# Key and query weights requested between the adaLN chunks, adaLN steps spread over six units, six PSUM banks for key units

## The chip, the cores and the metric

The program runs on all 8 NeuronCores of one Trainium2 chip. Each core has a matrix engine (PE), a vector engine (DVE), an activation engine (ACT), a general engine (POOL) and a sync engine (SP) that here only issues transfers; 16 DMA engines per core move data between HBM and the on-chip memory. Cores 0 to 3 are one die, cores 4 to 7 the other. The metric is the device time of the slowest core in microseconds (us). Three runs of the kernel before took 475.51, 476.68 and 476.87 us; the median is 476.68 us.

## The reference

One layer for two request groups, a prompt of 1024 tokens and a sample of 64 tokens on a past of 512. Both go through the same weights:

```
mod = silu(c) @ w_ada + b_ada;  shift, scale, gate = split(mod, 3)
h = x * (1 + scale) + shift                       # D = 2048 columns
z = h @ w_in                                      # qa ka va ga qb kb vb gb qi ki wi
oa = sliding window attention with sinks and a relative bias (16 heads, 2 key heads)
ob = top-k key selection by an indexer (qi, ki, wi), then attention on the selected keys
y = concat(oa * silu(ga), ob * silu(gb)) @ w_out
out = LayerNorm(ALPHA * x + gate * y)
```

Everything is float32. The outputs are the new rows of the prompt and the sample, and their keys and values. The keys of group B and of the indexer are needed for all 1024 prompt positions before any query can select among them, so their projection comes first.

## The kernel before, in words

Each core owns 128 prompt rows and 8 sample rows as queries, and projects the keys of all rows itself. No core talks to another.

**The first stage.** The 2048 input columns are taken in 8 blocks (`NP`) of two 128-column slices (`PK`). For a block, SP requests six transfers: four adaLN chunks of 1 MB each (`"ada"`, here a0 to a3: the weights that make shift and scale for these 256 columns), one chunk with the block's rows of the key and indexer-query weights (`"first"`, here f, 1.1 MB) and the rows of `x` for those columns (1.1 MB). The list `CHUNKS` sets the order of the chunks, and `load_x` stands behind the last chunk of a block. Chunks go into a ring of six buffers (`RING`): before chunk n is requested, SP waits until chunk n-6 has been used. An adaLN chunk is used when PE's `mod_step` has read it; f is used when `lo_of` has read it and PE's `own_sample_unit` and `sample_unit` of its block are done.

For block p, the adaLN weights are multiplied on PE (`mod_step`, eight steps k0 to k7, chunk a0 serves k0 and k1, and so on) while PE works on block p-1; `mod_rows` on DVE copies the result out, `mod_turn` on PE turns it to columns and `mod_columns` on DVE adds the bias. Then ACT applies scale and shift to the landed `x` (`modulate`, six activations in two halves i = 0 and 1), and DVE splits each half into a rounded part and a rest (`split_h`, a CAST and a TENSOR_TENSOR each). The weights are split as well: ACT rounds (`hi_of`), POOL subtracts (`lo_of`; in block 0 it is DVE).

PE then does one block as 14 units: own queries of the sample, sample keys, and twelve units u0 to u11 (`kv_unit`: eight key slots, two query slices, two slots of group A's keys), each as six matmuls, three for each half. Each unit has a PSUM bank, and DVE's `keep` reads that bank and adds it to the kept sum. With four banks (`KV_BANKS`), a unit must wait until the unit four before it has been read. The adaLN steps of the next block stand between the units: `ROW_UNIT` says up to which unit they are spread (unit 2; in the last pass unit 7), `TURN_UNIT` behind which one the turn stands, and `SPLIT_UNITS` behind which `keep` DVE does the two splits of the next block.

**The stages behind.** PE projects queries and gates in 32 weight tiles (1 MB each). Two of them are begun ahead of block 7's units (`EARLY_T`, 14 of their 16 steps), in banks 4 and 5. Between the tiles stand the indexer's logits, the scores, the top-k selection on DVE and attention of group A; then attention of group B, the output projection in 16 tiles, and the LayerNorm. In the LayerNorm the 16 output slices are in four parts: `centre` subtracts the mean, `scale` multiplies by the reciprocal deviation, and a last step applies gain and bias (for parts 3, 0 and 1 on ACT, for part 2 on DVE) ahead of the store of the part.

**At the start** PE first makes the bias lines (`lines`: five small matmuls of the relative bias with one-hot rows into banks 0 to 4); DVE copies them and ACT stores them to HBM. Then come the adaLN steps of block 0.

## Time and profile before

| | before |
|---|---|
| median of three runs | 476.68 us |
| the profiled execution | 477.7 us, its slowest core's span 475.9 us |
| spans of the eight cores | 472.8 to 475.9 us |
| PE busy | 430.4 us, 90% of the span |
| DVE, ACT, POOL busy | 287.1, 141.9, 103.8 us |
| bytes moved | 128.71 MB, mean 270 GB/s |
| mean granted clock of core 0 | 0.969 |

The span runs from the first to the last instruction of a core. The shares of busy time are means over stages that have different limits: in the first 165 us the DMA engines work without a pause, from about 150 us to 300 us PE does, and behind that DVE, ACT and PE take turns. The granted clock of PE is 1.00 at 2.4 GHz and 0.5 at 1.2 GHz.

### The profile page before, as it was taken

What the parts mean: (1) busy time and instruction counts of PE and PEld (TensorE: products, weight loads), DVE (VectorE), ACT (ScalarE), POOL (GpSimd) and SP (SyncE); (2) the same over time, 40 slices, a digit from 0 to 9 for tenths busy, and PEclk for the clock granted to TensorE, in tenths of its full rate; (3) what the DMA queues carried; (4) which work ended last, traced back from release to release, by engine and by line L of the source; (5) the groups of instructions that cost most, each with busy time, mean ns of one, the idle gap of its engine ahead of it and who ended that gap; (6) DMA issues with size and microseconds to landing.
All of it is one profiled execution on the core that took longest, in us unless ns stands there. A gap on an engine that the chain in (4) does not pass through costs nothing.

```text
span 475.9 us, 9026 instructions; the slowest of 8 cores (472.8 to 475.9 us)
## 1 busy us (share of the span) xinstructions
PE 430.4 (90%) x3721; PEld 341.6 (72%) x3721; DVE 287.1 (60%) x558; ACT 141.9 (30%) x278; POOL 103.8 (22%) x95
## 2 busy tenths in 40 slices
PE   0949989798898999999999999999999999999990
PEld 0226676575757699569999899998555558999990
DVE  2262654736547356599999998799576451212326
ACT  1043140422403131544112431210855534100114
POOL 0012350623506410040011230100323121002711
PEclk9968999899989999999999999999999999999996
DMA  7999999999999994775999998967799787099503
GB/s 228 320 338 330 339 336 337 327 345 336 339 339 341 341 314 159 227 263 178 269 310 294 297 303 250 262 245 267 179 299 302 291 282 250 21 331 335 200 0 94
DMA packets 25176, 128.71 MB, mean 270 GB/s; under 512 B 2992, under 2 KB 10112, under 8 KB 10672
## 3 DMA queue, kind: packets, MB, share of 16 engines
q1 hardware_dynamic: 18800, 121.73, 75.5%
q10 hardware_dynamic: 6336, 6.42, 7.0%
q8 instruction: 29, 0.48, 0.4%
q14 instruction: 11, 0.09, 0.1%
HBM read 126.48 MB, written 1.66 MB: 269 GB/s over the span
## 4 chain that ended last, share of the span: by engine, by line
PE 70%; DMA 12%; DVE 10%; issue 3%; ACT 2%; POOL 1%; ACTq 0%; DVEq 0%; SPq 0%
PE psum L1153 21%; PE psum L1192 13%; DMA rows_plain<-in_x_t 10%; PE psum L1017 6%; PE psum L1044 4%; PE psum L1262 4%; PE psum L1045 3%; PE psum L1046 3%; PE psum L1200 3%; PE psum L1288 3%; DVE rows_plain L915 2%; DMA scoring_plain<-in_onehot_s 2%; DVE kept L913 2%; PE psum L1235 2%; PE psum L1128 2%
## 5 line engine op out<-in xcount | busy, mean ns | idle before, releaser
L1153 PEld LDWEIGHTS psum<-kept 128*128 128x128 f32 x1024 | 120.6, 190 | 8.7 <-issue 7.7
L1153 PE MATMUL psum<-kept 128*128 128x136 f32 x1024 | 125.0, 281 | 0.0
L751 DVE TENSOR_TENSOR kept<-kept,psum 128x320 f32<-128x320 f32 (+3 forms) x98 | 42.5, 451 | 53.4 <-PE psum L1046 49.7
L1044 PE MATMUL psum<-weights_rounded,rows_rounded 128*128 128x320 f32 (+2 forms) x192 | 63.1, 328 | 6.7 <-DVE weights_rounded L392 3.1
L1192 PE MATMUL psum<-scoring_plain,kept 128*128 128x136 f32 x512 | 60.5, 280 | 0.0
L1192 PEld LDWEIGHTS psum<-scoring_plain,kept 128*128 128x128 f32 x512 | 59.7, 190 | 0.3 <-issue 0.3
L681 POOL TENSOR_SCALAR weights_plain<-weights_plain,kept 128x256 f32<-128x256 f32 (+3 forms) x34 | 26.5, 786 | 152.0 <-DVE kept L881 82.4
L1045 PE MATMUL psum<-weights_rounded,rows_rounded 128*128 128x320 f32 (+2 forms) x192 | 58.5, 305 | 0.0
L1046 PE MATMUL psum<-weights_rounded,rows_rounded 128*128 128x320 f32 (+2 forms) x192 | 58.1, 303 | 0.0
L392 POOL TENSOR_TENSOR weights_rounded<-kept,weights_rounded 128x1096 fp32r<-128x1096 f32 x14 | 35.5, 2556 | 88.9 <-ACT weights_rounded L472 88.9
L1044 PEld LDWEIGHTS psum<-weights_rounded,rows_rounded 128*128 128x128 f32 x192 | 36.9, 192 | 23.3 <-issue 14.3
L913 DVE MAX8 kept<-rows_plain 128x8 f32<-128x1024 f32 (+1 forms) x50 | 52.8, 1057 | 1.2
L915 DVE MATCH_REPLACE8 rows_plain<-kept,rows_plain 128x1024 f32<-128x1024 f32 (+1 forms) x50 | 52.0, 1041 | 0.0
L472 ACT ACTIVATE weights_rounded<-kept 128x1096 fp32r<-128x1096 f32 x16 | 17.0, 1110 | 88.3 <-DMA kept<-in_w_first 88.3
L481 ACT ACTIVATE rows_plain<-rows_plain,kept 128x72 f32<-128x72 f32 (+2 forms) x48 | 28.9, 681 | 28.8 <-DVE kept L724 22.4
L1045 PEld LDWEIGHTS psum<-weights_rounded,rows_rounded 128*128 128x128 f32 x192 | 37.0, 193 | 0.0
L1046 PEld LDWEIGHTS psum<-weights_rounded,rows_rounded 128*128 128x128 f32 x192 | 36.9, 192 | 0.0
L1017 PE MATMUL psum<-kept 128*2 128x256 f32 x512 | 36.4, 415 | 0.0
L569 ACT ACTIVATE weights_plain<-psum 128x512 f32<-128x512 f32 x42 | 23.3, 595 | 41.3 <-PE psum L1262 37.7
L558 ACT ACTIVATE weights_plain<-weights_plain,kept 128x257 f32<-128x257 f32 (+3 forms) x34 | 27.5, 812 | 14.0 <-DVE kept L855 9.7
L953 DVE SCALAR_TENSOR_TENSOR rows_plain<-psum,kept,scoring_plain 128x8 f32<-128x8 f32 (+1 forms) x32 | 7.7, 283 | 36.3 <-PE psum L1192 36.3
L1262 PEld LDWEIGHTS psum<-kept,weights_plain 128*128 128x128 f32 x160 | 17.1, 140 | 10.4 <-ACT weights_plain L569 6.2
(179 smaller groups left out, 446.9 us busy)
## 6 DMA issues: line engine op xcount, KB each, us to landing
kept<-in_w_tiles SPq DMA_DIRECT2D x48, 1024.0 KB, 9.7
kept<-in_w_ada_first SPq DMA_DIRECT2D x32, 1024.0 KB, 15.8
kept<-in_w_ada_gate SPq DMA_DIRECT2D x16, 1024.0 KB, 8.6
rows_plain<-in_x_t SPq DMA_DIRECT2D x8, 1096.0 KB, 22.5
kept<-in_w_first SPq DMA_DIRECT2D x8, 1096.0 KB, 20.8
weights_plain<-bias_lines ACTq DMA_DIRECT2D x16, 256.0 KB, 9.0
scoring_plain<-in_x_rows ACTq DMA_DIRECT2D x1, 1088.0 KB, 10.9
kept<-in_consts SPq DMA_DIRECT2D x1, 992.5 KB, 11.3
```

What stands on the lines that cost most here:

```text
L392: engine.tensor_tensor(w_lo[v % SS], raw, w_hi[v % SS].bitcast(F32), ALU.subtract).then_inc(lo_ready, 1)
L481: ins = act.activation(x[:, i, a:b], x[:, i, a:b], ACT.Identity, bias=m[:, i, w:w + 1], scale=m[:, PK + i, w:w + 1])
L751: dve.tensor_tensor(dst, dst, src, ALU.add).then_inc(kv_read, 1)
L913: dve.max(top, sc).then_inc(step, 1)
L915: dve.match_replace(sc, top, sc, TAKEN).then_inc(step, 1)
L1017: ins = pe.matmul(bank(6 + p % 2)[32 * j:32 * j + 2, 0:2 * P], c_t[:, 2 * k:2 * k + 2], w[:, c:c + 2 * P], start=(s == 0), stop=(s == MOD_ ...
L1044: pe.matmul(Z, hi, w_hi[f][:, c:c + n], start=(i == 0), stop=False)
L1045: pe.matmul(Z, hi, w_lo[f][:, c:c + n], start=False, stop=False)
L1046: ins = pe.matmul(Z, lo, w_hi[f][:, c:c + n], start=False, stop=(i == PK - 1))
L1153: ins = pe.matmul(tile_psum(t)[:, 0:ROWS], w[:, P * k:P * k + P], h_rows[:, k, :], start=(k == 0), stop=(k == KT - 1))
L1192: ins = pe.matmul(out_psum(t)[:, 0:ROWS], w[:, P * k:P * k + P], mixed[:, k, :], start=(k == 0), stop=(k == KT - 1))
L1262: ins = pe.transpose(B[:, P * b:P * b + P], pr[:, a:a + P], ident)
```

## The change

The diff has these parts.

- The order of requests. In blocks 1 to 7 the chunk f stands between a1 and a2; block 0 keeps its order. `x` is still requested last in its block. Since the ring has six buffers, other chunks now wait for other uses: a2 of block p+1 takes the buffer of f of block p.
- The adaLN steps stand behind units 0 to 5 rather than 0 to 2 (k0 and k1 behind u0, k2 behind u1, k3 behind u2, k4 and k5 behind u3, k6 behind u4, k7 behind u5), the turn behind u6, and the two splits behind the `keep` of u8 and u10 rather than u7 and u9. In the last pass (block 6) nothing of this moves.
- Six PSUM banks for the units of blocks 0 to 6, four for block 7, with the waits counted by bank (`kv_bank`, `bank_used`). Unit 0 waits for the first half of the split ahead of its first three matmuls and for the second half ahead of the others. The early tiles wait until the units that used banks 4 and 5 have been read.
- The bias lines move behind the adaLN turn of block 0, and into one bank at four places of the array; DVE copies them behind its first `keep`. The small vector `c_t` is requested by SP ahead of everything, and ACT requests the identity and the bias columns ahead of the tables of the lines.
- In the LayerNorm, `centre` of part 0 stands ahead of DVE's wait for the deviation, and `scale` of part 0 right behind that of part 3.

```diff
-KV_BANKS = 4
-ROW_UNIT, TURN_UNIT = [2] * 6 + [7], [3] * 6 + [8]
-SPLIT_UNITS = [(7, 9)] * 6 + [(10, 11)]
+KV_BANKS, LAST_BANKS = 6, 4
+ROW_UNIT, TURN_UNIT = [5] * 6 + [7], [6] * 6 + [8]
+SPLIT_UNITS = [(8, 10)] * 6 + [(10, 11)]
...
+def kv_bank(v):
+
+    last = BLOCK_UNITS * (NP - 1)
+    return v % KV_BANKS if v < last else (v - last) % LAST_BANKS
+
+
+def bank_used(v):
+
+    return max([u for u in range(v) if kv_bank(u) == kv_bank(v)], default=-1)
...
-CHUNKS = [c for p in range(NP) for c in [("ada", p * ADA_PER + q) for q in range(ADA_PER)] + [("first", p)]] \
+BLOCK_CHUNKS = [[0, 1, 2, 3, "first"]] + [[0, 1, "first", 2, 3]] * (NP - 1)
+CHUNKS = [("first", p) if q == "first" else ("ada", p * ADA_PER + q) for p in range(NP) for q in BLOCK_CHUNKS[p]] \
...
+        sp.dma_start(c_t, io["c_t"]).then_inc(c_loaded, 16)
...
-            if (kind, i) == ("ada", ADA_PER - 1):
-                load_x(0)
-            if kind == "first" and i:
-                load_x(i)
+            if kind == "ada" and i % ADA_PER == ADA_PER - 1:
+                load_x(i // ADA_PER)
...
-            src = bank(v % KV_BANKS)[:, 0:n]
+            src = bank(kv_bank(v))[:, 0:n]
...
+                if p == 0 and u == 0:
+                    copy_lines()
...
+        centre(dve, 0)
         dve.wait_ge(std_ready, 1)
         dve.reciprocal(rstd, rstd).then_inc(rstd_ready, 1)
         scale(dve, 3)
-        for n in (0, 1, 2):
+        scale(dve, 0)
+        for n in (1, 2):
             centre(dve, n)
             scale(dve, n)
...
-                pe.wait_ge(h_split, PK * (p + 1))
-                pe.wait_ge(lo_ready, PK * (p + 1))
-            if v >= KV_BANKS:
-                pe.wait_ge(kv_read, v + 1 - KV_BANKS)
-            Z = bank(v % KV_BANKS)[:, 0:n]
+                pe.wait_ge(h_split, PK * p + 1)
+                pe.wait_ge(lo_ready, PK * p + 1)
+            if v == TILE_BANK:
+                pe.wait_ge(lines_ready, 1)
+            if bank_used(v) >= 0:
+                pe.wait_ge(kv_read, bank_used(v) + 1)
+            Z = bank(kv_bank(v))[:, 0:n]
             for i in range(PK):
                 f = (PK * p + i) % SS
+                if u == 0 and i:
+                    pe.wait_ge(h_split, PK * p + i + 1)
+                    pe.wait_ge(lo_ready, PK * p + i + 1)
...
-        lines()
         pe.wait_ge(c_silu, 1)
         for k in range(MOD_STEPS):
             mod_step(0, k)
         pe.wait_ge(ident_loaded, 16)
         mod_turn(0)
+        lines()
...
         pe.wait_ge(h_kept, EARLY_K)
+        pe.wait_ge(kv_read, BLOCK_UNITS * (NP - 1) - 2)
         for t in range(EARLY_T):
             project(t, 0, EARLY_K)
```

What moves can be seen in the order of instructions on three engines. First SP, one block's requests in the middle of the first stage; `in_w_ada_first` is an adaLN chunk, `in_w_first` is f, `in_x_t` is x. Before:

```order
L416 DMA kept<-in_w_ada_first 128x2048 [waits kv_done,lo_ready]
L416 DMA kept<-in_w_ada_first 128x2048 [waits ada_used] x3
L416 DMA kept<-in_w_first 128x2192 [waits ada_used]
L424 DMA rows_plain<-in_x_t 128x2192 [waits kv_done,h_kept,h_split]
L416 DMA kept<-in_w_ada_first 128x2048 [waits kv_done,lo_ready]
```

And now, one block:

```order
L430 DMA kept<-in_w_ada_first 128x2048 [waits ada_used] x2
L430 DMA kept<-in_w_first 128x2192 [waits ada_used]
L430 DMA kept<-in_w_ada_first 128x2048 [waits kv_done,lo_ready]
L430 DMA kept<-in_w_ada_first 128x2048 [waits ada_used]
L438 DMA rows_plain<-in_x_t 128x2192 [waits kv_done,h_kept,h_split]
```

The wait for PE's own and sample units (`kv_done`) stood ahead of a0 of the block after next; it now stands ahead of a2 of the next block.

Second DVE, from a block's own unit to the first `keep` of the next block; L751 and L762 are `keep`, L715 and L726 `mod_rows`, L724 and L735 `mod_columns`, the pairs of CAST and TENSOR_TENSOR with `rows_rounded` the two splits. Before:

```order
L751 TENSOR_TENSOR kept<-kept,psum 128x320 [waits kv_read,kv_done] x3
L715 COPY kept<-psum 128x256 [waits mod_turned,ada_used]
L751 TENSOR_TENSOR kept<-kept,psum 128x320 [waits kv_read,kv_done]
L724 TENSOR_TENSOR kept<-psum,kept 128x8 [waits h_ready,mod_turned]
L751 TENSOR_TENSOR kept<-kept,psum 128x320 [waits kv_read,kv_done] x4
L734 CAST rows_rounded<-rows_plain 128x1096 [waits kv_done,h_ready]
L736 TENSOR_TENSOR rows_rounded<-rows_plain,rows_rounded 128x1096 [waits h_hi]
L751 TENSOR_TENSOR kept<-kept,psum 128x260 [waits kv_read,kv_done] x2
L734 CAST rows_rounded<-rows_plain 128x1096 [waits kv_done,h_ready]
L736 TENSOR_TENSOR rows_rounded<-rows_plain,rows_rounded 128x1096 [waits h_hi]
L751 TENSOR_TENSOR kept<-kept,psum 128x256 [waits kv_read,kv_done] x2
```

And now:

```order
L762 TENSOR_TENSOR kept<-kept,psum 128x320 [waits kv_read,kv_done] x6
L726 COPY kept<-psum 128x256 [waits mod_turned,ada_used]
L762 TENSOR_TENSOR kept<-kept,psum 128x320 [waits kv_read,kv_done]
L735 TENSOR_TENSOR kept<-psum,kept 128x8 [waits h_ready,mod_turned]
L762 TENSOR_TENSOR kept<-kept,psum 128x320 [waits kv_read,kv_done]
L762 TENSOR_TENSOR kept<-kept,psum 128x260 [waits kv_read,kv_done]
L745 CAST rows_rounded<-rows_plain 128x1096 [waits kv_done,h_ready]
L747 TENSOR_TENSOR rows_rounded<-rows_plain,rows_rounded 128x1096 [waits h_hi]
L762 TENSOR_TENSOR kept<-kept,psum 128x260 [waits kv_read,kv_done]
L762 TENSOR_TENSOR kept<-kept,psum 128x256 [waits kv_read,kv_done]
L745 CAST rows_rounded<-rows_plain 128x1096 [waits kv_done,h_ready]
L747 TENSOR_TENSOR rows_rounded<-rows_plain,rows_rounded 128x1096 [waits h_hi]
```

The copy and the bias step of the next block's adaLN stand three `keep`s later, and each split one `keep` later.

Third PE at the start of a block: L1061 and L1084 are the own unit, L1074 and L1097 the sample unit, the rest is unit 0. Before:

```order
L1061 MATMUL psum<-kept,rows_plain 8x130 [waits kv_read,hs_ready,ring_loaded3]
L1061 MATMUL psum<-kept,rows_plain 8x130 x7
L1074 MATMUL psum<-kept,rows_plain 64x288 [waits kv_read]
L1074 MATMUL psum<-kept,rows_plain 64x288 x3
L1044 MATMUL psum<-weights_rounded,rows_rounded 128x320 [waits kv_read,lo_ready,h_split]
L1045 MATMUL psum<-weights_rounded,rows_rounded 128x320
L1046 MATMUL psum<-weights_rounded,rows_rounded 128x320
L1044 MATMUL psum<-weights_rounded,rows_rounded 128x320
```

And now:

```order
L1084 MATMUL psum<-kept,rows_plain 8x130 [waits kv_read,hs_ready,ring_loaded1]
L1084 MATMUL psum<-kept,rows_plain 8x130 x7
L1097 MATMUL psum<-kept,rows_plain 64x288 [waits kv_read]
L1097 MATMUL psum<-kept,rows_plain 64x288 x3
L1069 MATMUL psum<-weights_rounded,rows_rounded 128x320 [waits kv_read,lo_ready,h_split]
L1070 MATMUL psum<-weights_rounded,rows_rounded 128x320
L1071 MATMUL psum<-weights_rounded,rows_rounded 128x320
L1069 MATMUL psum<-weights_rounded,rows_rounded 128x320 [waits lo_ready,h_split]
```

The second half of unit 0 has a wait of its own, and the first half waits for one split instead of two.

## Rows read from the trace of the kernel before

**Rows 1.** Spans by core: us from first to last instruction, mean granted clock.
```profile
core 0: 475.9 us, clock 0.969
...
core 7: 472.8 us, clock 0.981
```

**Rows 2.** Timeline of ACT, core 7: start us, us, instruction [idle before <-releaser].
```profile
142.05 3.63 ACT L481 ACTIVATE rows_plain<-rows_plain,kept 128x72 f32<-128x72 f32 x6 [1.44 <-DMA rows_plain<-in_x_t]
```

**Rows 3.** Timeline of ACT, core 0: `hi_of` (L472) and `modulate` (L481).
```profile
125.54 3.61 ACT L481 ACTIVATE rows_plain<-rows_plain,kept 128x72 f32<-128x72 f32 x6 [0.76 <-DMA rows_plain<-in_x_t]
141.78 2.13 ACT L472 ACTIVATE weights_rounded<-kept 128x1096 fp32r<-128x1096 f32 x2 [12.63 <-DMA kept<-in_w_first]
144.99 3.61 ACT L481 ACTIVATE rows_plain<-rows_plain,kept 128x72 f32<-128x72 f32 x6 [1.09 <-DMA rows_plain<-in_x_t]
...
167.75 3.61 ACT L481 ACTIVATE rows_plain<-rows_plain,kept 128x72 f32<-128x72 f32 x6 [5.65 <-DVE kept L724]
```

**Rows 4.** Stretches: length, busy us of each engine, PE clock, DMA share, GB/s.
```profile
150.00:170.00 20.00, 18.58 (x169) 12.70 (x170) 9.92 (x23) 4.37 (x7) 5.56 (x4) 1.00 0.97 337
170.00:190.00 20.00, 20.00 (x168) 18.64 (x167) 12.07 (x24) 3.09 (x8) 0.98 (x2) 1.00 0.69 224
```

**Rows 5.** Timeline of PE around blocks 5 and 6, and the turn for block 7.
```profile
131.39 0.63 PE L1061 MATMUL psum<-kept,rows_plain 128*8 128x130 f32 x16 [2.58 <-DVE kept L751]
...
150.53 0.63 PE L1061 MATMUL psum<-kept,rows_plain 128*8 128x130 f32 x16 [0.88 <-DVE kept L751]
151.09 1.19 PE L1074 MATMUL psum<-kept,rows_plain 128*64 128x288 f32 x8
...
153.17 0.39 PE L1044 MATMUL psum<-weights_rounded,rows_rounded 128*128 128x320 f32 x1 [0.89 <-DVE kept L751]
...
153.98 0.31 PE L1046 MATMUL psum<-weights_rounded,rows_rounded 128*128 128x320 f32 x1
154.22 0.61 PE L1017 MATMUL psum<-kept 128*2 128x256 f32 x8
...
155.85 0.61 PE L1017 MATMUL psum<-kept 128*2 128x256 f32 x8
...
166.95 0.50 PE L1027 MATMUL psum<-kept 128*128 128x4 f32 x4
```

**Rows 6.** Timeline of DVE: the two splits of block 6 and the keeps between.
```profile
147.25 1.46 DVE L734 CAST rows_rounded<-rows_plain 128x1096 fp32r<-128x1096 f32 x1
148.74 1.30 DVE L736 TENSOR_TENSOR rows_rounded<-rows_plain,rows_rounded 128x1096 fp32r<-128x1096 f32 x1
149.96 0.75 DVE L751 TENSOR_TENSOR kept<-kept,psum 128x260 f32<-128x260 f32 x2
150.63 0.72 DVE L734 CAST rows_rounded<-rows_plain 128x1096 fp32r<-128x1096 f32 x1
151.39 1.30 DVE L736 TENSOR_TENSOR rows_rounded<-rows_plain,rows_rounded 128x1096 fp32r<-128x1096 f32 x1
```

**Rows 7.** Timeline of POOL, `lo_of` of block 6.
```profile
143.04 5.08 POOL L392 TENSOR_TENSOR weights_rounded<-kept,weights_rounded 128x1096 fp32r<-128x1096 f32 x2 [11.97 <-ACT weights_rounded L472]
```

**Rows 8.** Timeline at the end of the LayerNorm, all engines.
```profile
464.72 0.41 ACT L633 ACTIVATE rows_plain<-rows_plain,kept 128x136 f32<-128x136 f32 x1
465.17 1.00 DVE L980 RECIPROCAL rows_plain<-rows_plain 128x136 f32<-128x136 f32 x1 [0.54 <-ACT rows_plain L633]
...
466.85 0.72 DVE L369 TENSOR_TENSOR rows_plain<-rows_plain 128x544 f32<-128x544 f32 x1
466.96 4.80 ACT L639 ACTIVATE rows_plain<-rows_plain,kept 128x136 f32<-128x136 f32 x12 [1.83 <-DVE rows_plain L377]
...
472.52 0.38 ACTq L398 DMA_DIRECT2D out_y_t<-rows_plain  x1
```

**Rows 9.** A short stretch behind an idle time of PE; columns as in rows 4.
```profile
132.00:134.00 2.00, 2.00 (x11) 0.68 (x8) 1.97 (x4) 0.00 (x0) 0.00 (x0) 0.51 0.98 349
```

**Rows 10.** Transfers: issuing queue, count, size, us from issue to landing.
```profile
out_y_t<-rows_plain ACTq DMA_DIRECT2D x1, 272.0 KB, 3.0
```

More of the change, by code:

```diff
@@ L454, in _ @@
     def _(act):
-        act.dma_start(c_t, io["c_t"]).then_inc(c_loaded, 16)
+        act.dma_start(ident, io["ident"]).then_inc(ident_loaded, 16)
+        act.dma_start(b_col, io["b_col"]).then_inc(b_loaded, 16)
         for dst, name in ((relb, "rel_bias"), (onehot, "onehot"), (onehot_s, "onehot_s")):
             act.dma_start(dst, io[name]).then_inc(line_loaded, 16)
-        act.dma_start(ident, io["ident"]).then_inc(ident_loaded, 16)
-        act.dma_start(b_col, io["b_col"]).then_inc(b_loaded, 16)
         act.wait_ge(c_loaded, 16)
@@ L992, in lines @@
             pe.wait_ge(line_loaded, 16 * LINE_CONSTS)
-            pe.matmul(bank(0)[0:HEADS, 0:NREL], relb[:, 0:HEADS], onehot, start=True, stop=True)
-            pe.matmul(bank(1)[0:HEADS, 0:NREL], relb[:, HEADS:], onehot, start=True, stop=True)
-            pe.matmul(bank(2)[0:HEADS, 0:NREL_S - A_FROM], relb[:, 0:HEADS], onehot_s[:, A_FROM:], start=True, stop=True)
-            pe.matmul(bank(3)[0:HEADS, :], relb[:, HEADS:], onehot_s[:, 0:512], start=True, stop=True)
-            pe.matmul(bank(4)[0:HEADS, 0:NREL_S - 512], relb[:, HEADS:], onehot_s[:, 512:], start=True, stop=True).then_inc(lines_done, 1)
+            B = bank(TILE_BANK)
+            pe.matmul(B[0:HEADS, 0:NREL], relb[:, HEADS:], onehot, start=True, stop=True, tile_position=(0, 0))
+            pe.matmul(B[32:32 + HEADS, 0:NREL], relb[:, 0:HEADS], onehot, start=True, stop=True, tile_position=(0, 32))
+            pe.matmul(B[64:64 + HEADS, 0:NREL_S - A_FROM], relb[:, 0:HEADS], onehot_s[:, A_FROM:], start=True, stop=True, tile_position=(0, 64))
+            pe.matmul(B[96:96 + HEADS, :], relb[:, HEADS:], onehot_s[:, 0:512], start=True, stop=True, tile_position=(0, 96))
+            pe.matmul(B[0:HEADS, NREL:NREL + NREL_S - 512], relb[:, HEADS:], onehot_s[:, 512:], start=True, stop=True, tile_position=(0, 0))\
+              .then_inc(lines_done, 1)
         pe.wait_ge(psum_zeroed, 1)
@@ L1060, in own_sample_unit @@
                     c = W1 * i + KVB + KVA + QW * j
-                    ins = pe.matmul(bank(v % KV_BANKS)[32 * j:32 * j + OWN_S, 0:QW], xs[p % 2][:, i, X_ROWS:X_ROWS + OWN_S], w[:, c:c + QW],
+                    ins = pe.matmul(bank(kv_bank(v))[32 * j:32 * j + OWN_S, 0:QW], xs[p % 2][:, i, X_ROWS:X_ROWS + OWN_S], w[:, c:c + QW],
                                     start=(i == 0), stop=(i == PK - 1), tile_position=(0, 32 * j))
@@ L1069, in sample_unit @@
             if p:
-                pe.wait_ge(kv_read, v + 1 - KV_BANKS)
+                pe.wait_ge(kv_read, bank_used(v) + 1)
             for i in range(PK):
```

24 lines of the change are left out of this document (12 added, 12 removed).

## The prediction

> **What bounds the kernel now.** I read the spans of all cores first, then the busy times by stretch, then the timelines of ACT, DVE and PE around the last two blocks of the first stage, and last the end.
>
> The spans differ by 3.1 us between cores 0 and 7 [rows 1]. The start of `modulate` for block 6, that is the landing of that block's x, differs by nearly as much: 144.99 us on core 0 [rows 3], 142.05 on core 7 [rows 2]. From there to the end core 0 takes 475.9 - 144.99 = 330.9 us and core 7 takes 472.8 - 142.05 = 330.8. So the time is the landing of x of block 6 plus a rest that is the same everywhere, and a change of the first stage counts only as far as it moves that landing or shortens what follows directly.
>
> The landing is set by the DMA engines: between the x of block 5 (125.54) and of block 6 (144.99) lie six transfers [rows 3], 19.45 / 6 = 3.24 us each, and the engines are 0.97 busy in the next stretch, still inside the stage [rows 4]. The bytes do not change. What PE, ACT or DVE do earlier in blocks 0 to 5 ends in a wait for the next x.
>
> Behind x of block 6 comes a chain: `modulate` 144.99; first split on DVE 147.25 to 150.04, two `keep`s, second split 150.63 to 152.69 [rows 6]; unit 0 of block 6 on PE at 153.17, which ends at 153.98 + 0.31 = 154.29 [rows 5]. PE waited 0.88 us ahead of the own unit and 0.89 ahead of unit 0, both for a `keep` on DVE [rows 5]. From 154.3 on PE has no gap worth naming: it is busy 18.58 of 20 us to 170, and nearly all that is missing are these two waits, then 20.00 of 20 to 190 [rows 4]. So a shift of the end of that unit 0 should go through to the end.
>
> **The change part by part.** Durations are from the profiled execution, 477.7 us with a span of 475.9; the median of the runs is 476.68, so I work out a difference and take it from the median.
>
> *Order of requests.* x of block 6 stays the sixth of its block and lands as before; a3 takes the place in which f landed, at 141.78 [rows 3]. SP asks for `c_t` first, which puts off the first weights by at most one issue, 0.38 us for the one on ACT's queue [rows 8]; the identity that ACT requests meanwhile keeps the engines at work for part of it, which bounds it at 0 to 0.4. I take 0.1 later.
>
> *adaLN steps over six units.* When a3 has landed, at 141.8, these still come ahead of `modulate`: k6 (0.61), u5 with k7 (one pair, 155.85 - 154.22 = 1.63), u6 (1.63 - 0.61 = 1.02), and the turn up to ACT's start (166.95 to 167.75, 0.80) [rows 3, 5]. Together 4.06: `modulate` starts at 145.9 rather than 144.99, 0.9 later. This is the cost of the edit. POOL's `lo_of` ran until 143.04 + 5.08 = 148.12 [rows 7], since f landed just before x; now f lands 6.5 us earlier, and it is over.
>
> *Splits.* The first half of x is ready 3.61 / 2 = 1.8 us after the start [rows 3], at 147.7. Before, the first CAST took 1.46 while POOL was at work, the second 0.72 [rows 6]. Now both take 0.72: a split is 0.72 + 1.30 and some gaps, 2.06 (150.63 to 152.69). First split to 149.7, two `keep`s 0.67 (149.96 to 150.63), second split to 152.45: 0.24 earlier than 152.69, in spite of the late start.
>
> *Own and sample units, unit 0, banks.* With six banks neither unit waits for the splits: after the turn (145.9 - 0.3 = 145.6) PE has u7 to u11, at most 6 x 0.147 = 0.88 each by the spacing from 153.17 to 153.98 (five steps), so 4.4, to 150.0; own 0.63 and sample 1.19 [rows 5] to 151.8; the first half of unit 0, some 0.5, to 152.3. The second half starts at 152.5 and ends at 153.1. Before it was 154.29: 1.2 earlier, of which 0.24 is the split, 0.48 the wait for a bank behind it (152.69 to 153.17) and 0.5 the half unit that is already done. The bounds: 0.5 if a3 lands 0.7 later than f did, 1.8 if `modulate` were not put off (0.9, less the 0.3 for which PE would then be late).
>
> *Block 7, early tiles, tiles.* Block 6's steps and splits stand where they stood; PE works without a wait there, so finer waits and other banks give nothing. The early tiles' new wait is for the `keep` of u9, and PE has u10 and u11 to do meanwhile. Tile chunks 3 to 5 are requested later, behind the own unit of block 7, but PE has that whole block to do first. All 0; without that cover a late tile would cost one transfer, 3.24.
>
> *Bias lines.* They move on PE and DVE within blocks 0 and 1, in front of waits for x. 0 either way.
>
> *LayerNorm.* The deviation is ready on ACT at 464.72 + 0.41 = 465.13, and DVE waits 0.54 for it [rows 8]. `centre` (0.72) now fills that wait and runs 0.2 over; it is gone from between the scales, so DVE ends 0.5 earlier. ACT's twelve last steps (4.80 in a row from 466.96) start 0.2 later and end at 472.0 instead of 471.8. The last store, issued at 472.52, goes out at 472.0. It then falls together with SP's last one, which may give that back: 0 to 0.5 earlier, I take 0.3.
>
> Sum: 0.1 - 1.2 - 0.3 = -1.4 us; 477.7 - 1.4 = 476.3 for an execution like the profiled one, 476.68 - 1.4 = **475.3 us** against the median.
>
> **The rivals.**
>
> *The gain is eaten in the steps (476.4).* PE must come to k6 before a3 lands. If it is late there, or a3 is late, `modulate` moves by as much and only the LayerNorm's 0.3 is left. For it: the cover is thin, 1 to 2 us. Against it: in block 6 the same steps ran in a steady pattern of 1.63 us.
>
> *x of block 6 lands earlier (473.6).* Core 0 gets it 2.9 us later than core 7 although both move the same bytes. SP now asks for less ahead, so engines that are ahead must wait, and if they share what limits them, the late ones gain. Half to all of the 2.9 could be had: 476.68 - 1.4 - 1.7 = 473.6. Against it: the share is near 1 in either case, and an engine slow for a reason of its own stays so.
>
> *Requests come too late and the DMA engines run dry (480.1, the other side).* Before, SP's wait for the own and sample units stood ahead of a0, with four transfers of the block after it still to land. Now it stands ahead of a2, when at most a0, a1 and f are out. Sample units end 151.8 - 145.0 = 6.8 us after x has landed; f lands 3 x 3.24 = 9.7 after. A lone store of 272 KB takes 3.0 [rows 10], of which its bytes are 0.8 at 337 GB/s [rows 4]: 2.2 of lead. The cushion is 9.7 - 6.8 - 2.2 = 0.7 us. PE's clock decides: after an idle time of 2.58 ahead of the own unit of block 5 [rows 5] the granted clock was 0.51, the 1.2 GHz level, in the two us from 132 [rows 9]; 3 us at that level cost 1.5 and so leave the engines dry for 0.8 in the block, or more if the waits for a2 and a3 hold PE at the low level longer. Six requests of that kind (blocks 2 to 7): 6 x 0.8 = 4.8 later, less 1.4: +3.4. Against it: idle times of 0.88 and 0.89 ahead of block 6 were followed by a clock of 1.00 [rows 4, 5], and the new waits should be of that size.
>
> The Trainium skill speaks for that rival: "TensorE: Matmul & The Clock Gate", section "HAM oscillation — how this bites in real kernels", tells of a kernel whose matmuls wait for a DMA in every step of the loop, fall back to half clock in each wait and pay for it each time. By that rule the new waits inside the units would make every block slow, and the time would be that of this rival. The trace agrees for the wait of 2.58 us and not for those of 0.9.
>
> **How the numbers follow.** Forecast 0.45, its own range 474.2 to 476.2; gain eaten 0.19; earlier landing 0.18; dry engines 0.18. About 0.3% (1.4 us) is what a measurement of this kernel can tell from no change. The forecast lies on that border, 0.23 to 0.22; with 0.18 of the earlier landing, faster is 0.41. Same is 0.22 + 0.15 of the second case + 0.03 of the last = 0.40; slower 0.04 + 0.15 = 0.19. The range runs from a little under the third case to a little over the middle between no change and the last: 473.0 to 478.8.
>
> **What would show it.** On ACT, `modulate` of block 6 about 0.9 us after x has landed, waiting for DVE's `mod_columns`; on DVE, CASTs of 0.72 in the splits; on PE, no wait for `keep` ahead of the own unit, and unit 0 of block 6 cut in two, its end 8.1 us behind x rather than 9.3; on every core, the rest from x of block 6 to the end some 1.5 us shorter than 330.9. It is wrong if x of block 6 lands more than 1 us earlier or later than 145, if the DMA share falls inside the first stage, or if PE gets a new wait behind 154 us.

## The result, and the profile after

The changed kernel takes 480.28 us (median of 7 runs) where the kernel before, run beside it, takes 477.46: a ratio of 1.0066, interval [1.0051, 1.0082], some 3 us slower. On a second chip the same pair gave 1.0073 [1.0049, 1.0097]. The forecast of 475.3 us and its range are missed, and the sign is wrong; 480.1 was the price of the rival "requests come too late and the DMA engines run dry". How much of that is luck is said further down.

The spans of the cores come first, as before in [rows 1].

```profile
core: us from the first to the last instruction, mean granted TensorE clock
core 0: 474.3 us, clock 0.991
core 1: 480.8 us, clock 0.987
...
core 4: 472.6 us, clock 0.990
...
core 7: 479.4 us, clock 0.983
```

They lie 8.2 us apart (472.6 to 480.8), where [rows 1] had 3.1. Next, ACT's start of `modulate` for block 6, on core 1 and then on core 4; it answers to [rows 2, 3] (L492 was L481).

```profile
151.53 3.61 ACT L492 ACTIVATE rows_plain<-rows_plain,kept 128x72 f32<-128x72 f32 x6 [10.79 <-DVE kept L735]
...
143.30 3.62 ACT L492 ACTIVATE rows_plain<-rows_plain,kept 128x72 f32<-128x72 f32 x6 [7.79 <-DVE kept L735]
```

From there to the end it is 480.8 - 151.53 = 329.3 us on core 1 and 472.6 - 143.30 = 329.3 on core 4, against 330.9 and 330.8 before. So the split that the prediction argued from still holds in this execution: behind the start of `modulate` a rest that is nearly the same on all cores (329.2 to 329.6), now 1.5 us shorter, and ahead of it a first stage that now ends anywhere between 143.3 and 151.5 us. The loss lies ahead of `modulate` of block 6. On the mean of the cores x of block 6 landed 3.0 us later than before (146.09 instead of 143.09), and `modulate` then waited 1.27 us for its columns, up to 2.76 on core 3, where the forecast had 0.9. Counted from the landing of x, the rest is therefore only 0.25 us shorter (330.57 instead of 330.82).

The chain of waits of core 1 in that stage (start, duration, what) shows a loop that the kernel before does not have (on its core 0, no request in that chain from 60 to 160 us waits for the sample unit): L1097 is the sample unit, SPq the request, `kept<-in_w_ada_first` the transfer of a3, and L1037 the adaLN step that waits for it.

```profile
111.69 1.15 PE psum L1097 x8
112.90 0.33 SPq L430
113.27 11.78 DMA kept<-in_w_ada_first
125.10 0.61 PE psum L1037 x8
...
133.15 1.15 PE psum L1097 x8
134.36 0.33 SPq L430
134.73 11.26 DMA kept<-in_w_ada_first
146.03 0.61 PE psum L1037 x8
```

When a3 has landed at 125.10, PE needs 9.26 us (to 134.36) for the last steps, the turn, the other units and the next block's own and sample units; only then may SP ask for the next a2 and a3, and a3 needs 11.67 us more, to 146.03. A turn of the loop is 20.9 us. The prediction reckoned 19.45 us a block, the pace of the DMA engines alone. The windows of the same core through the stage (busy time of PE, PEld, DVE, ACT, POOL; granted clock, DMA share, GB/s) show what the engines lost; below them the same windows of core 0 of the kernel before:

```profile
53.00:72.00 19.00, 17.38 (x162) 12.09 (x163) 9.51 (x20) 5.74 (x8) 6.33 (x4) 1.00 0.97 305
72.00:92.00 20.00, 16.95 (x158) 11.88 (x160) 9.27 (x19) 5.74 (x8) 6.32 (x4) 1.00 0.99 328
92.00:110.00 18.00, 15.97 (x140) 10.87 (x137) 8.38 (x19) 4.47 (x7) 5.44 (x3) 1.00 0.93 302
110.00:129.00 19.00, 15.47 (x147) 9.88 (x146) 8.92 (x18) 3.42 (x4) 5.91 (x4) 1.00 0.98 309
```

```profile
53.00:72.00 19.00, 16.77 (x168) 12.70 (x166) 10.69 (x21) 5.74 (x8) 6.68 (x4) 1.00 0.98 335
72.00:92.00 20.00, 15.82 (x154) 12.13 (x154) 10.93 (x20) 5.75 (x8) 7.14 (x4) 0.98 0.99 331
92.00:110.00 18.00, 17.75 (x164) 12.89 (x156) 9.73 (x18) 5.75 (x8) 6.19 (x4) 0.93 1.00 343
110.00:129.00 19.00, 16.73 (x164) 12.67 (x164) 10.53 (x20) 5.59 (x8) 5.96 (x4) 1.00 0.99 340
```

That is 302 to 328 GB/s where the kernel before had 331 to 343. The clock is 1.00 in all four of the changed kernel, so PE's clock is not what makes this loop long; between 35 us and `modulate` of block 6 it fell once on this core, to 0.50 between 148 and 150, behind the last wait for a3, and the PE part of that turn took 10.75 instead of 9.26.

### The profile page after: what moved, and what is told of

It reads as the page before. It is cut to its first block, busy times and chain, and to the rows that moved or that the text cites. A ratio compares the mean times of both kernels' runs of the same rounds, so it can differ in the third digit from the quotient of the medians.

```text
span 480.8 us, 9033 instructions; the slowest of 8 cores (472.6 to 480.8 us)
## 1 busy us (share of the span) xinstructions
PE 433.7 (90%) x3721; PEld 337.6 (70%) x3721; DVE 282.9 (59%) x558; ACT 142.0 (30%) x278; POOL 100.5 (21%) x95
## 3 DMA queue, kind: packets, MB, share of 16 engines
HBM read 126.48 MB, written 1.66 MB: 267 GB/s over the span
## 4 chain that ended last, share of the span: by engine, by line
PE 68%; DMA 19%; DVE 7%; ACT 2%; issue 1%; SPq 1%; POOL 1%; POOLq 0%; DVEq 0%; ACTq 0%
PE psum L1176 20%; DMA kept<-in_w_ada_first 19%; PE psum L1216 12%; PE psum L1069 5%; PE psum L1286 4%; PE psum L1071 3%; PE psum L1070 3%; PE psum L1224 3%; PE psum L1037 3%; PE psum L1312 3%; DVE rows_plain L931 2%; DVE kept L929 2%; PE psum L1259 2%; PE psum L1151 2%; PE psum L1097 1%
## 5 line engine op out<-in xcount | busy, mean ns | idle before, releaser
L762 DVE TENSOR_TENSOR kept<-kept,psum 128x320 f32<-128x320 f32 (+3 forms) x98 | 42.3, 451 | 68.5 <-PE psum L1071 64.8
L1069 PE MATMUL psum<-weights_rounded,rows_rounded 128*128 128x320 f32 (+2 forms) x192 | 65.5, 341 | 6.3 <-DVE rows_rounded L747 5.3
L1037 PE MATMUL psum<-kept 128*2 128x256 f32 x512 | 40.9, 419 | 24.4 <-DMA kept<-in_w_ada_first 24.4
L1069 PEld LDWEIGHTS psum<-weights_rounded,rows_rounded 128*128 128x128 f32 x192 | 36.5, 190 | 32.2 <-issue 19.7
L1070 PE MATMUL psum<-weights_rounded,rows_rounded 128*128 128x320 f32 (+2 forms) x192 | 58.4, 304 | 0.0
L1071 PE MATMUL psum<-weights_rounded,rows_rounded 128*128 128x320 f32 (+2 forms) x192 | 58.3, 304 | 0.0
L492 ACT ACTIVATE rows_plain<-rows_plain,kept 128x72 f32<-128x72 f32 (+2 forms) x48 | 28.9, 681 | 85.0 <-DVE kept L735 57.6
L1037 PEld LDWEIGHTS psum<-kept 128*2 128x2 f32 x512 | 8.9, 86 | 41.6 <-DMA kept<-in_w_ada_first 20.3
```

Source lines behind the costliest of these rows:

```text
L492: ins = act.activation(x[:, i, a:b], x[:, i, a:b], ACT.Identity, bias=m[:, i, w:w + 1], scale=m[:, PK + i, w:w + 1])
L762: dve.tensor_tensor(dst, dst, src, ALU.add).then_inc(kv_read, 1)
L1037: ins = pe.matmul(bank(6 + p % 2)[32 * j:32 * j + 2, 0:2 * P], c_t[:, 2 * k:2 * k + 2], w[:, c:c + 2 * P], start=(s == 0), stop=(s == MOD_ ...
L1069: pe.matmul(Z, hi, w_hi[f][:, c:c + n], start=(i == 0), stop=False)
L1070: pe.matmul(Z, hi, w_lo[f][:, c:c + n], start=False, stop=False)
L1071: ins = pe.matmul(Z, lo, w_hi[f][:, c:c + n], start=False, stop=(i == PK - 1))
```

## The experiments

Theory A: too little is requested ahead. In the new order a2 of the next block takes f's buffer, so it is asked for only when the own and sample units have run, and engines go dry. Rival B: something else in the change (the steps over six units, the start, PE's waits) makes the stage late, whatever the order. Ratios are to the kernel before on the same chip.

**The order undone** (everything else as changed):

```diff
-BLOCK_CHUNKS = [[0, 1, 2, 3, "first"]] + [[0, 1, "first", 2, 3]] * (NP - 1)
+BLOCK_CHUNKS = [[0, 1, 2, 3, "first"]] * NP
...
-            if kind == "ada" and i % ADA_PER == ADA_PER - 1:
-                load_x(i // ADA_PER)
+            if (kind, i) == ("ada", ADA_PER - 1):
+                load_x(0)
+            if kind == "first" and i:
+                load_x(i)
```

> The changed kernel with one part undone: f (key and query weights) is again the fifth chunk of its block and x is requested behind it, so that SP's wait for the own and sample units stands ahead of a0 of the block after next, as in the kernel before. Steps over six units, six banks, the late bias lines and the LayerNorm order stay. Theory A (too little is requested ahead: a2 of the next block waits for the own and sample units of this one, and DMA engines run out of work): x of block 6 lands at 142 to 145 us on every core again, the rest behind it is about 1 us shorter than the 330.8 of before, so 0.996 to 0.999 of the kernel before. Rival B (the spread steps and the late turn make PE late, whatever the order): x of block 6 still lands up to 5 us late on some cores, 1.004 to 1.008.

Measured: 1.0008 [0.9993, 1.0022]. The slowdown is gone, so it hangs on the order; but the gain that A expected is not there either (x of block 6 landed at 145.0 to 147.7 us, not at 142 to 145), which the later runs take up.

**The new order alone**, on the kernel before:

```diff
-CHUNKS = [c for p in range(NP) for c in [("ada", p * ADA_PER + q) for q in range(ADA_PER)] + [("first", p)]] \
+BLOCK_CHUNKS = [[0, 1, 2, 3, "first"]] + [[0, 1, "first", 2, 3]] * (NP - 1)
...
```

> The kernel before with the order of requests alone: f between a1 and a2 in blocks 1 to 7, x behind a3; steps over three units, four banks and all else as before. Theory A: slower by as much as the whole change or more, since the steps behind units 0 to 2 now wait for a2 and a3 with nine units still behind them, so that the own and sample units and with them the request come at about 8 us behind x instead of 5.8: 1.007 to 1.03. Rival B (it is the spread of the steps): 0.998 to 1.002.

Measured: 1.0316 [1.0276, 1.0357], 15 us, a little more than A's range and far from B's. With the steps in units 0 to 2, PE stops at unit 2 for a3 and the sample units come later still. So the other parts of the change win back most of what the order costs; the spread over six units, which B accused, is the likely one, but it was not tried apart from the six banks and the half waits. On core 0 the engines are plainly dry in one window (0.65 busy, 208 GB/s):

```profile
92.00:110.00 18.00, 15.02 (x124) 12.18 (x124) 9.36 (x18) 5.73 (x8) 6.43 (x4) 0.88 0.65 208
```

**f in fourth place, and f in second place** (the changed kernel otherwise):

```diff
-BLOCK_CHUNKS = [[0, 1, 2, 3, "first"]] + [[0, 1, "first", 2, 3]] * (NP - 1)
+BLOCK_CHUNKS = [[0, 1, 2, 3, "first"]] + [[0, 1, 2, "first", 3]] * (NP - 1)
```

```diff
-BLOCK_CHUNKS = [[0, 1, 2, 3, "first"]] + [[0, 1, "first", 2, 3]] * (NP - 1)
+BLOCK_CHUNKS = [[0, 1, 2, 3, "first"]] + [[0, "first", 1, 2, 3]] * (NP - 1)
```

> The changed kernel with f one place later, between a2 and a3. Then a3 of the next block, not a2, waits for the own and sample units: one transfer of 1 MB, 3.24 us, more is requested ahead; all else as changed, and a3 still lands just ahead of x. Theory A: x of block 6 at 142 to 145 us on all cores as in the kernel before, the rest behind it 329.3 us as in the changed kernel: 0.995 to 0.998. Rival B: like the changed kernel, 1.004 to 1.008, since the steps and the turn stand where they stood.

> The changed kernel with f one place earlier, between a0 and a1: a1 of the next block waits for the own and sample units, one transfer less is requested ahead. Theory A: at the request, 5.8 us behind x, only a0 and f are out, which land by 6.5; with some 2.2 us from request to first data the engines are without work for 1.5 us or more in each of six blocks, on top of the changed kernel's loss: x of block 6 lands at 155 to 165 us, 1.02 to 1.04 of the kernel before. Rival B: like the changed kernel, 1.004 to 1.008.

Measured: fourth 0.9993 [0.9978, 1.0007], second 1.0413 [1.0377, 1.0449]. With the change (third) and the run with the order undone (fifth) that is a dose and its effect: 1.041, 1.007, 0.999, 1.001 for second to fifth place. When SP must wait for the sample units, 2, 3, 4 and 6 transfers of the next block have already been requested. A's direction holds from the second to the fourth place; between the fourth and the fifth there is no difference clear of the intervals, and A's gain of 0.2 to 0.5% at the fourth place is not there.

The landings on the sixteen DMA engines of each core show the dose directly. For each request from 25 us to the landing of x of block 6, take the time from the request to the moment when the first engine has finished the transfer requested just before it, and of these the shortest on each core:

| place of f | shortest such time, over the eight cores, us | ratio |
| --- | --- | --- |
| second | -3.8 to -2.4 | 1.041 |
| third (the change, two executions) | -1.0 to 1.2 | 1.007 |
| fourth | 0.1 to 2.7 | 0.999 |
| fifth (order undone) | 4.3 to 6.8 | 1.001 |
| kernel before (two executions) | 3.2 to 7.8 | 1 |

Where the time is negative, an engine had nothing of this queue left to fetch when the request went out.

**The kernel before and the changed one again, on one chip**, for their traces:

> The kernel before, unchanged, for its trace and the spans of its eight cores on this chip. Theory A: modulate of block 6 starts at about 146.0 us on the mean of the cores (mean span 476.8 less a rest of 330.8), and ahead of it the landings on the sixteen DMA engines of one transfer spread over 4 us or more. Rival B: it starts at about 147 us, as in the kernels with the order undone, and then the gain of the rest went somewhere behind it.

> The changed kernel, unchanged, on the same chip as the others. Theory A: ratio 1.004 to 1.010, and x of block 6 later than in the kernel before by 2 to 5 us on the slowest cores, with a rest of 329.3. Rival B: the same time, but with x of block 6 within 1 us of the kernel before and the loss behind it.

The changed kernel's ratio was 1.0073 [1.0049, 1.0097]. The two profiled executions, as means over the eight cores, give the balance that the prediction had tried to draw up:

| us | before | changed | difference |
| --- | --- | --- | --- |
| x of block 6 has landed | 145.42 | 148.08 | +2.66 |
| `modulate` waits on for its columns | 0.02 | 0.36 | +0.34 |
| `modulate` to the LayerNorm's deviation | 319.54 | 318.34 | -1.20 |
| deviation to the end | 11.12 | 11.37 | +0.25 |
| span | 476.10 | 478.15 | +2.05 |
| span of the slowest core | 477.3 | 481.7 | +4.4 |

The landing of x runs from 144.6 to 146.4 over the cores before and from 143.9 to 151.6 now, and the slowest core is the time. Which core it is changes from run to run. It goes with the rate: from 47 to 140 us every core of the kernel before moved 331 or 332 GB/s; now the four cores on which x landed at 149.2 or later moved 309 to 318, the other four 321 to 330.

**Steps back over three units**, with the order undone:

```diff
-ROW_UNIT, TURN_UNIT = [5] * 6 + [7], [6] * 6 + [8]
-SPLIT_UNITS = [(8, 10)] * 6 + [(10, 11)]
+ROW_UNIT, TURN_UNIT = [2] * 6 + [7], [3] * 6 + [8]
+SPLIT_UNITS = [(7, 9)] * 6 + [(10, 11)]
```

> The changed kernel with f fifth and x behind it (as in the run with the order undone), and the adaLN steps again over the first three units with the turn at unit 3 and the splits at units 7 and 9; the six banks, the half waits, the LayerNorm and the start stay changed. Theory A (what is requested ahead decides): the adaLN buffers come free in units 0 to 2 again, not 0 to 5, so their requests go out earlier; x of block 6 lands about 1.1 us earlier on the mean of the cores than with the order undone alone, level with the kernel before on this chip (about 146.0 us), and the rest from there stays under 330: ratio 0.996 to 0.999. Rival B (the start or the six banks make block 0 and 1 late, not the steps): x of block 6 stays at 147 us or later and the ratio stays 1.000 to 1.002.

Measured: 1.003 [1.0014, 1.0046]. `modulate` of block 6 came at 145.6 us on the mean, as A said, but the rest grew to 331.8, so A's time fell. Its core 3 shows why (the timelines: DVE's CAST of the first split, POOL's `lo_of` beside it, the second half of PE's unit 0):

```profile
148.71 2.00 DVE L747 CAST rows_rounded<-rows_plain 128x1096 fp32r<-128x1096 f32 x1 [1.47 <-ACT rows_plain L494]
...
145.04 5.08 POOL L404 TENSOR_TENSOR weights_rounded<-kept,weights_rounded 128x1096 fp32r<-128x1096 f32 x2 [12.61 <-ACT weights_rounded L485]
...
154.74 0.42 PE L1071 MATMUL psum<-weights_rounded,rows_rounded 128*128 128x320 f32 x1 [1.53 <-DVE rows_rounded L749]
```

The window behind that wait, on the same core:

```profile
155.00:160.00 5.00, 5.00 (x31) 3.10 (x30) 1.80 (x6) 0.00 (x0) 0.00 (x0) 0.66 1.00 331
```

With f just ahead of x, POOL still works when the split begins, and the CAST takes 2.00 us (0.72 alone [rows 6]). The half waits now let PE begin unit 0 and stand 1.53 us inside it, and the granted clock from 155 to 160 is 0.66; the kernel before kept 1.00 there on all eight cores. The six cores of this run whose clock fell below 1.00 between 150 and 160 have a rest of 331.7 to 332.6, the two that kept it 330.4 and 331.2. So here the banks and half waits paid only with f early, and the early f only with enough requested ahead. In the run with the order undone cores 2 and 4 alone lost the clock there (0.75 and 0.72 from 155 to 160), and their rest was 331.7 and 331.8 against 329.2 to 330.2 on the others, which is a part of why it gained nothing. Whether the later adaLN requests were the other part is not settled: the kernel before was not traced on that chip.

**Two buffers more.** The changed kernel with its order, but f of blocks 3 to 6 in two buffers of their own, in memory that is idle between the bias lines and the scores; the ring's six buffers then hold four transfers a block:

```diff
+MORE_FIRST = range(3, 7)
...
+        if kind == "first" and i in MORE_FIRST:
+            b = RING + i % 2
+        else:
+            b, n = n % RING, n + 1
...
```

> The changed kernel with all its edits and its order of requests; the key and query weights f of blocks 3 to 6 get two buffers of their own, in the memory that the bias lines need at the start and the scores later, so the six buffers of the ring hold four transfers a block instead of five and SP need not wait for the own and sample units ahead of a2. Theory A (too little is requested ahead): from block 4 on no landing depends on the path on PE; x of block 6 starts modulate at 145 to 146.5 us on all cores, within 2 us of each other, instead of 144 to 152; the rest stays 329.3 to 329.8; ratio 0.996 to 0.9995. Rival B (the order itself, or the steps over six units, make the stage late): x of block 6 as late as in the changed kernel, up to 150 us and more, ratio 1.004 to 1.010.

Measured: 1.0015 [1.0001, 1.003]. Between A's range and the changed kernel's: most of the loss goes. `modulate` of block 3 came at 88.4 us on the mean (86.4 in the kernel before, on the second chip), the 2 us that blocks 1 to 3 lose without the buffers; blocks 4 and 5 then ran at 19.7 us each (19.6 before), block 6 at 20.5 (19.9). So `modulate` of block 6 came at 146.2 to 151.0, not within A's 145 to 146.5: A's time and place are both missed by a little.

**The new order alone with these two buffers** (the edit of the run before, on the kernel before with the new order):

```diff
...
+BUF, LAST, NTH = buffers()
...
-            sp.dma_start(ring[n % RING][:, 0:src.shape[1]], src).then_inc(ring_loaded[n % RING], 16)
+            sp.dma_start(ring[BUF[n]][:, 0:src.shape[1]], src).then_inc(ring_loaded[BUF[n]], 16)
...
```

> The kernel before with the new order of requests alone and with the same two buffers for f of blocks 3 to 6. Without them this order cost 15 us. Theory A: the loss goes, but for what blocks 1 to 3 lose before the buffers come in (modulate of block 3 was 1 to 7 us late then): ratio 1.002 to 1.012. Rival B (the order with the steps over three units costs for a reason other than the buffers, PE at half clock behind its waits for a3 say): ratio 1.02 or more.

Measured: 1.0071 [1.0051, 1.0091], from 1.0316 without them: as A. Of the 15 us that the order cost by itself, 3.3 were left.

**Three buffers,** for f of blocks 1 to 6 (the third in the memory of the sample's tables and constants, which the changed kernel fills from 158.98 us on); the edit is shown against the run with two buffers:

```diff
-MORE_FIRST = range(3, 7)
+MORE_FIRST = {1: 0, 2: 1, 3: 2, 4: 0, 5: 1, 6: 2}
...
```

> The changed kernel with all its edits and its order of requests; f of blocks 1 to 6 now goes through three buffers outside the ring (one in the memory that the sample's tables and constants need later, two where the bias lines are at the start), so the requests run ahead from block 1 on and not from block 4. Theory A (too little is requested ahead; what was left of the loss arose in blocks 1 to 3): modulate of block 3 starts at 86.5 us on the mean of the cores instead of 88.4, as in the kernel before; x of block 6 at 145.5 to 147; rest 329.3 to 329.8; ratio 0.996 to 1.000. Rival B (what is left has another cause, the start or engines that now run too far apart): block 3 at 88 us or more, ratio 1.001 to 1.003 as with two buffers.

Measured: 0.9993 [0.9977, 1.0008], on the chip where the changed kernel had 1.0073. x of block 6 landed at 145.55 on the mean (145.42 before), between 143.6 and 147.1. The windows of its slowest core, to be set beside those of the changed kernel above:

```profile
47.00:68.00 21.00, 19.29 (x177) 13.73 (x176) 10.84 (x23) 6.41 (x10) 6.32 (x4) 1.00 0.99 328
68.00:88.00 20.00, 17.59 (x163) 11.97 (x162) 10.27 (x20) 5.20 (x8) 6.32 (x4) 1.00 0.99 331
88.00:110.00 22.00, 19.50 (x179) 13.89 (x178) 11.19 (x22) 7.41 (x12) 5.51 (x4) 1.00 0.98 333
```

And SP's wait for the sample unit (us in total, times, longest), first in the kernel before, then in the changed kernel, then here:

```profile
SPq L412 <- PE psum L1074: 79.3, 8, 13.3
```

```profile
SPq L426 <- PE psum L1097: 109.2, 8, 17.4
```

```profile
SPq L452 <- PE psum L1125: 25.1, 2, 17.3
```

SP waits a lot in the kernel before as well, 79.3 us, without harm: what counts is how much is still to land while it waits. With three buffers the first engine was never done less than 3.2 us behind a request (3.2 to 4.8 over the cores), and from 47 to 140 us every core moved 331 to 333 GB/s. What was changed is where f lands and, with it, what SP waits for; the order and all else stayed, and the lateness of x went. Theory A stands; B's "the order itself" falls.

**The LayerNorm.** With x level again, the rest from its landing was 330.1 on the mean, 0.6 shorter than before, not the 1.5 that the prediction wanted. The balance above puts some of that at the end, where a gain of 0.3 had been predicted. Two runs: the three buffers with the LayerNorm as before (the edit shown), and the kernel before with the LayerNorm as changed.

```diff
-        centre(dve, 0)
         dve.wait_ge(std_ready, 1)
         dve.reciprocal(rstd, rstd).then_inc(rstd_ready, 1)
         scale(dve, 3)
-        scale(dve, 0)
-        for n in (1, 2):
+        for n in (0, 1, 2):
```

> The kernel with three buffers for f, and the LayerNorm's end as in the kernel before (the deviation waited for, then centre and scale of parts 0 to 2 in turn). In the changed kernel POOL's centre of part 3 takes 1.87 us beside DVE's centre of part 0 rather than 1.33, so scale of part 3 waits for it, ACT's twelve steps start 2.77 us behind the deviation rather than 2.24, and from the deviation to the end it takes 11.4 to 11.6 us rather than 11.1. Theory A (this is why the rest is only 1.2 us shorter, not 2.4): 11.0 to 11.3 from the deviation to the end, twelve steps at 2.24; rest from modulate of block 6 to the end 329.0 to 329.3; ratio 0.996 to 0.999. Rival B (the end is set by the stores, whichever order the LayerNorm has): 11.4 to 11.7 us, rest 329.5, ratio 0.998 to 1.001 as without it.

> The kernel before with the LayerNorm of the changed one alone: DVE's centre of part 0 ahead of its wait for the deviation. Theory A: POOL's centre of part 3 takes 1.8 to 1.9 us instead of 1.33, the twelve steps of ACT start 2.7 to 2.8 us behind the deviation instead of 2.24, and from the deviation to the end it takes 11.3 to 11.7 us instead of 11.1, so the edit costs 0.2 to 0.5 us where a gain of 0.3 was predicted. Rival B: the end comes 0.3 us sooner, at 10.8, and the loss seen in the changed kernel's end came from its other edits.

Measured: the first gives 0.9983 [0.9966, 1.0], the lowest ratio of all, though its interval overlaps that of the three buffers alone, and 11.13 us from the deviation to the end; the second, one run, gives 11.54. The rows of POOL's `centre` of part 3, ACT's deviation and its twelve steps, in the run that undid the edit and then in the one that had it alone:

```profile
466.27 1.33 POOL L405 TENSOR_TENSOR rows_plain<-rows_plain 128x544 f32<-128x544 f32 x1 [3.89 <-DVE rows_plain L1022]
...
466.23 0.41 ACT L672 ACTIVATE rows_plain<-rows_plain,kept 128x136 f32<-128x136 f32 x1
468.47 4.81 ACT L678 ACTIVATE rows_plain<-rows_plain,kept 128x136 f32<-128x136 f32 x12 [1.83 <-DVE rows_plain L413]
```

```profile
467.93 1.87 POOL L369 TENSOR_TENSOR rows_plain<-rows_plain 128x544 f32<-128x544 f32 x1 [3.89 <-DVE rows_plain L978]
...
467.89 0.41 ACT L633 ACTIVATE rows_plain<-rows_plain,kept 128x136 f32<-128x136 f32 x1
470.67 4.81 ACT L639 ACTIVATE rows_plain<-rows_plain,kept 128x136 f32<-128x136 f32 x12 [2.37 <-DVE rows_plain L377]
```

POOL's `centre` takes 0.54 us longer when DVE's runs beside it, so ACT's steps start 2.78 us behind the deviation instead of 2.24. All eight cores of both runs show these values (within 0.01).

## Why the prediction was wrong, and where it was right

**"x of block 6 stays the sixth of its block and lands as before": this step failed.** It counted the transfers and not what each request waits for: a2 and a3 of the next block now wait for the own and sample units of this one. It cost 2.7 us on the mean of the cores and 6.8 on core 3 (second chip, 144.77 to 151.59), against a predicted 0.

**The cushion of that rival was mis-sized.** The mechanism was in the prediction and got a chance of 0.18, at a cushion of "9.7 - 6.8 - 2.2 = 0.7 us". That its price of 480.1 lies beside the measured 480.28 is luck: it was put together from 0.8 us a block for PE at its low clock, which is not what happened, from a gain of 1.4 that came out smaller, and from a median of 476.68 where the kernel before took 477.46 beside the changed one. On core 1 the terms came out kinder than in that sum: x of block 5 landed at 129.2, the request went out at 134.36, 5.1 later rather than 6.8, and f of block 6 landed at 138.6, 9.4 later. By the prediction's sum that leaves 2.1 us, and yet the stage ran late. The sum took the sixteen DMA engines for one server. On core 1 the last engine finished f of block 6 4.24 us behind the request at 134.36, but the first one only 1.15 behind it, less than the 2.2 of lead that the prediction reckoned. In the kernel before, the first engine finishes x of block 6 3.9 to 7.6 us ahead of the last one (the landings on the engines, eight cores, the run on the second chip): those that are ahead need the next request that much earlier. In the changed kernel the spread is 1.9 to 3.9 there (2.1 to 4.5 in the first execution), and 4.2 to 6.9 again with three buffers: the engines that were ahead had been made to wait.

The Trainium skill tells of such engines: "DMA: Bandwidth & Descriptors", section "Why a DMA increments its semaphore by 16 and not by 1", says that a transfer runs on up to sixteen engines that finish independently, and that only the full count means that all has landed. The trace agrees (3.9 to 7.6 us from first to last).

**"PE's clock decides": wrong for most of the loss.** Three of the last four times that PE went from a3 to the request on core 1, it took the same 9.26 us at full clock, behind waits for a3 of 1.90, 1.17 and 0.98 us. The cores' mean granted clock was 0.983 to 0.991, where the kernel before had 0.969 to 0.981. The section of the Trainium skill that the prediction cited, "HAM oscillation — how this bites in real kernels" in "TensorE: Matmul & The Clock Gate", would put the loss in the clock behind each wait; the trace agrees with it in the last of the four alone, with 10.75 instead of 9.26 us.

**The rival "x lands earlier" had its sign turned round.** It saw that engines that are ahead must wait, and hoped that the late ones gain by it. They did not: the rate of the core as a whole fell.

**The head: right in mechanism, somewhat too large.** The prediction wanted unit 0 to end 1.2 us earlier against x; `modulate` put off, less the shorter way from there to the deviation, gives 0.36 - 0.02 - 1.20 = -0.86 us with the changed kernel and 0.60 - 0.02 - 1.66 = -1.08 with three buffers (317.88 to the deviation). In the first execution, where `modulate` waited longer for its columns, it is 1.27 - 0.02 - 1.77 = -0.52. One reading in that sum was off and hid nothing: the five steps from 153.17 to 153.98 are 0.162 us each and not 0.147, while u7 to u11 took 3.90 us (151.04 to 154.94, core 1) instead of 4.4. On core 1, DVE's two splits and PE's own, sample and first units read, on their timelines:

```profile
153.43 0.73 DVE L745 CAST rows_rounded<-rows_plain 128x1096 fp32r<-128x1096 f32 x1
...
156.08 0.72 DVE L745 CAST rows_rounded<-rows_plain 128x1096 fp32r<-128x1096 f32 x1
156.84 1.30 DVE L747 TENSOR_TENSOR rows_rounded<-rows_plain,rows_rounded 128x1096 fp32r<-128x1096 f32 x1
...
154.94 0.63 PE L1084 MATMUL psum<-kept,rows_plain 128*8 128x130 f32 x16
155.50 1.19 PE L1097 MATMUL psum<-kept,rows_plain 128*64 128x288 f32 x8
156.63 0.41 PE L1069 MATMUL psum<-weights_rounded,rows_rounded 128*128 128x320 f32 x1
...
158.19 0.41 PE L1069 MATMUL psum<-weights_rounded,rows_rounded 128*128 128x320 f32 x1 [0.87 <-DVE rows_rounded L747]
158.44 0.31 PE L1070 MATMUL psum<-weights_rounded,rows_rounded 128*128 128x320 f32 x1
158.59 0.31 PE L1071 MATMUL psum<-weights_rounded,rows_rounded 128*128 128x320 f32 x1
```

Both CASTs take 0.72 or 0.73, not 1.46 [rows 6]; the own unit has no wait ahead of it (it had 0.88, [rows 5]); the second split is done 158.14 - 151.53 = 6.61 us behind the start of `modulate` (predicted 6.55), unit 0 ends 7.37 behind it (predicted 7.2).

**Block 7 and the tiles at 0: nearly.** Tile chunks are requested later, and on some cores one came late; core 3 in the second run of the changed kernel:

```profile
174.85 3.37 PE L1176 MATMUL psum<-kept 128*128 128x136 f32 x27 [0.46 <-DMA kept<-in_w_tiles]
```

On that core the way to the deviation was 318.7 us, on core 0, which has no such wait, 317.8.

**The LayerNorm at -0.3: this step failed.** It is +0.25 to +0.5. The step moved `centre` into DVE's wait and did not look at what POOL does in that wait, though ACT's twelve steps in [rows 8] hang on POOL's `centre` of part 3. The Trainium skill's "SBUF — State Buffer", section "SBUF: two separate sides", says that DVE and POOL share one pair of ports, which a DVE instruction with two inputs in that memory and a POOL instruction cannot use at once, and that whichever starts second blocks until the other's instruction is done. Here DVE's `centre` starts 0.04 us ahead of POOL's and ends 0.69 behind POOL's start; by that rule POOL would lose these 0.69, the trace has 0.54.

**`c_t` first, +0.1:** too small to tell; x of block 0 landed 0.15 us later on the mean of the cores in the first pair of executions and 0.04 earlier in the second.

Open: that the missing look-ahead causes the loss is shown, how it turns into lost rate only in part. The rate fell further than the DMA share: on the four late cores of the second chip 309 to 318 GB/s at 0.96 to 0.99 from 47 to 140 us, against 331 or 332 at 0.99 to 1.00 before. So the larger part of the lost rate is packets that took longer, not engines that stood idle. With three buffers both came back, but why packets are slower while engines wait for requests was not tried. Nor is it shown why some cores lose over 6 us and others nothing.

## What to carry to other kernels

When a change reorders requests into a ring, write down for each request whose use frees its buffer, and close the loop: from the landing, through the work, to the request, to the next landing, and compare it with the pace of the DMA engines. Reckon the cushion from the engine that is ahead, not from the landing of the whole transfer: here a request that came 0.1 to 2.7 us ahead of the first engine's end at its tightest cost nothing, one that came between 1.2 us ahead and 1.0 behind cost 0.7%, and one 2.4 to 3.8 behind cost 4%. And before work is moved into an engine's wait, look at what the engine that shares its memory port does in the same stretch.

## What the runs showed of the hardware

In the kernel before, with requests running ahead and the engines 0.99 busy, the sixteen engines of a core end x of block 0 within 2.3 to 3.9 us of each other and x of block 6 within 3.9 to 7.6; that kernel is the fast one, so the drift by itself is no sign of loss. With a late request once a block the spread at block 6 is 1.9 to 4.5 us, and the rate falls. One transfer less in hand (f from the fourth to the third place) cost some 3.5 us, and one less again (the second) some 16 more. And a DMA share of 0.96 to 0.99 can go with 309 to 318 GB/s as well as with 331: the share does not show that requests are short.
